# A half-product scheme in the feed-forward part: another order of the block products in the first pair of each quarter

### Which function is being tuned?

```python
hn = rmsnorm(x, norm2_g) * (1 + sc2) + sh2
x  = x + gt2 * (jnp.square(jax.nn.relu(hn @ w_ff1)) @ w_ff2)     # w_ff1 (1024, 4096), w_ff2 (4096, 1024)
modf = (c_act @ final_ada_w + final_ada_b)
shf, scf = jnp.split(modf, 2, axis=-1)
y = rmsnorm(x, final_norm_g) * (1 + scf) + shf
```

### What does the change do?

In the first pair of quarters 0 to 2 the products come in the order P1, P5, P2, P6, P3, P7, then P1 of the second pair, then P4 of the first. L12 and L22 of that pair are split one by one into slots of their own, S4 and S3 swap slots with them from pair to pair, and the high and low halves of R21 are made by themselves, ahead of R22 and T2. The snapshots and `z_add`s of ACT and DVE are reordered: the snapshot of P4 and the second residual of a pair move behind the start of the next pair, and T4 is summed later. The number of matmuls is unchanged. Apart from this, the first scaling of the output no longer waits for `shift_done`; VectorE's own wait for it ahead of the first use of the rows stays. `parts`, `operands` and `outputs` only give the counts that the semaphores reach under the new order.

```diff
+PRODUCTS = {"P1": ("L11", R11), "P5": ("S1", T1), "P6": ("S2", T2), "P3": ("S4", R22), "P7": ("S3", T3),
+            "P2": ("L12", R21), "P4": ("L22", T4)}
+ORDER = [(0, p) for p in ("P1", "P5", "P2", "P6", "P3", "P7")] + [(1, "P1"), (0, "P4")] + \
+        [(1, p) for p in ("P5", "P6", "P3", "P7", "P2", "P4")] + \
+        [(m, p) for m in (2, 3) for p in ("P1", "P5", "P6", "P3", "P7", "P2", "P4")]
...
+            out_bank = {"P5": BANK_C, "P3": BANK_C, "P2": BANK_A}.get(p, 2 * (m % 2))
+            pe.wait_ge(S["op_ready"], operands(q, m, name))
+            if p == "P1":
+                if m < 2:
+                    pe.wait_ge(S["bank_free"], ordinal(N_FF + 16 * q + 8) + 1 + m)
+                    pe.wait_ge(S["summed"], kept(N_FF + 16 * q + 8) + 1 + m)
                 else:
+                    pe.wait_ge(S["snapped"], 4 * (i - 1))
+            elif p == "P5" and m:
+                pe.wait_ge(S["z_added"], outputs(q, m - 1, "Z12"))
+            elif p == "P2" and m:
+                pe.wait_ge(S["z_added"], outputs(q, m - 1, "Z11"))
+            elif p == "P2":
+                pe.wait_ge(S["bank_free"], ordinal(n) + 2)
+                pe.wait_ge(S["summed"], kept(n) + 2)
+            elif p == "P6":
+                pe.wait_ge(S["snapped"], 4 * i + 1)
+            elif p == "P3":
+                pe.wait_ge(S["snapped"], 4 * i + 2)
+            elif p == "P7":
+                pe.wait_ge(S["snapped"], 4 * i + 3)
+            elif p == "P4":
+                pe.wait_ge(S["z_added"], outputs(q, m, "Z22"))
...
+                    pe.wait_ge(S["f_split"], 16 * q + 4 * k + {R11: 1, T1: 1, R21: 2, R22: 3, T2: 3, T3: 4, T4: 4}[op])
...
+            for m, p in ORDER:
+                block_product(q, m, p)
...
             else:
+                act.wait_ge(S["tmp_free"], N_FF + 16 * q + t - N_WA + 3)
+                AC(fo[:, 0, u, R21, :], rf[:, R21, :], ACT.Copy).then_inc(S["f_hi_done"], 1)
                 act.wait_ge(S["f_raw"], 12 * q + 3 * u + 2)
-                AC(fo[:, 0, u, R21:T2 + 1, :], rf[:, R21:T2 + 1, :], ACT.Copy).then_inc(S["f_hi_done"], 1)
+                AC(fo[:, 0, u, R22:T2 + 1, :], rf[:, R22:T2 + 1, :], ACT.Copy).then_inc(S["f_hi_done"], 1)
...
+                if q < 3 and t == 7:
+                    s43_hi(q, 0)
                 f_hi(q, t)
                 if q < 3:
-                    if b:
+                    if t == 4:
+                        first_hi(q, 0)
+                    if t == 5:
                         f_hi_late(q, t)
-                    if t >= 4:
-                        op_hi(q, 0, t - 4)
-
-        def snapshot(i, at, bank, out):
-
-            act.wait_ge(S["part_done"], 7 * i + at + 1)
-            AC(out, bank, ACT.Copy).then_inc(S["snapped"], 1)
+                        s12_hi(q, 0)
+                    elif t == 6:
+                        single_hi(q, "L12")
+                    elif t == 7:
+                        first_snapshots(q, 0, "P1")
+                        single_hi(q, "L22")
+                        f_hi_late(q, t)
+                        first_snapshots(q, 0, "P5")
...
         def ff2(q):
 
             for m in range(4):
-                i, n = pair_of(q, m), N_FF + 16 * q + 8 + 2 * m
-                chain, more = gp[:, 2 * (m % 2), 0:HALF], gp[:, BANK_C, 0:HALF]
-                act.wait_ge(S["tmp_free"], n - N_WA + 1)
-                snapshot(i, 0, chain, xp[:, 0, 0:HALF])
+                n = N_FF + 16 * q + 8 + 2 * m
+                if m:
+                    if m == 2:
+                        s43_hi(q, m)
+                    else:
+                        low_row_hi(q, m)
+                    snapshot(q, m - 1, "P4", gp[:, 2 * ((m - 1) % 2), 0:HALF], xp[:, 1, 0:HALF])
+                    first_snapshots(q, m, "P1")
                 if m < 3:
-                    op_hi(q, m + 1, 0)
-                act.wait_ge(S["tmp_free"], n - N_WA + 2)
-                snapshot(i, 1, more, xp[:, 1, HALF:T])
-                snapshot(i, 2, chain, xp[:, 0, HALF:T])
+                    first_hi(q, m + 1)
+                if m:
+                    first_snapshots(q, m, "P5")
+                snapshot(q, m, "P6", gp[:, 2 * (m % 2), 0:HALF], xp[:, 0, HALF:T])
                 if m < 3:
-                    op_hi(q, m + 1, 1)
+                    s12_hi(q, m + 1)
+                    if m == 1:
+                        low_row_hi(q, m + 1)
+                    else:
+                        s43_hi(q, m + 1)
                 else:
-                    act.wait_ge(S["part_done"], 7 * i + 5)
+                    act.wait_ge(S["part_done"], parts(q, 3, "P7"))
                     w_next(n + 2)
-                if m < 3:
-                    op_hi(q, m + 1, 2)
-                snapshot(i, 6, chain, xp[:, 1, 0:HALF])
-                if m < 3:
-                    op_hi(q, m + 1, 3)
-                else:
+                    snapshot(q, m, "P4", gp[:, 2 * (m % 2), 0:HALF], xp[:, 1, 0:HALF])
                     w_next(n + 3)
...
-            if t == 0:
-                act.wait_ge(S["shift_done"], 2)
...
                     f_sum(T2, R22, T1, "tmp_free", squared).then_inc(S["f_raw"], 1)
                     f_sum(T3, R22, R12, "tmp_free", squared)
-                    f_sum(T4, R21, T2, "f_raw", 12 * q + 3 * u + 2).then_inc(S["f_raw"], 1)
+                    dve.wait_ge(S["f_hi_done"], 16 * q + 4 * u + 2)
+                    TT(fo[:, 1, u, R21, :], rf[:, R21, :], fo[:, 0, u, R21, :].bitcast(F32), ALU.subtract)\
+                        .then_inc(S["f_split"], 1)
                     if t < 6:
                         lo_split(n + 2, (n + 2) % 4)
-                    dve.wait_ge(S["f_hi_done"], 12 * q + 3 * u + 2)
-                    f_lo(q, t, R21, T2 + 1)
-                    dve.wait_ge(S["f_hi_done"], 12 * q + 3 * u + 3)
+                    dve.wait_ge(S["f_hi_done"], 16 * q + 4 * u + 3)
+                    f_lo(q, t, R22, T2 + 1)
+                    f_sum(T4, R21, T2, "f_raw", 12 * q + 3 * u + 2).then_inc(S["f_raw"], 1)
+                    if t == 7:
+                        op_lo(q, 0, "S4")
+                    dve.wait_ge(S["f_hi_done"], 16 * q + 4 * u + 4)
                     f_lo(q, t, T3, T4 + 1)
                     if t == 7:
-                        op_lo(q, 0, 3)
+                        op_lo(q, 0, "L22", single=True)
...
         def ff2(q):
             for m in range(4):
                 i, n = pair_of(q, m), N_FF + 16 * q + 8 + 2 * m
                 chain, more, alone = (gp[:, x, 0:HALF] for x in (2 * (m % 2), BANK_C, BANK_A))
+                if m:
+                    op_lo(q, m, "S4" if m == 2 else "L12")
+                    dve.wait_ge(S["snapped"], 4 * i)
+                    add_residual(2 * m - 1, 1).then_inc(S["tmp_free"], 1)
                 if m < 3:
-                    dve.wait_ge(S["part_done"], 7 * i + 1)
-                    op_lo(q, m + 1, 0)
-                    op_sums(q, m + 1, 0)
+                    op_lo(q, m + 1, "L11")
+                    s12_sums(q, m + 1)
+                if m == 0:
+                    dve.wait_ge(S["snapped"], 4 * i + 1)
+                    z_add(q, m, "P2", alone, xp[:, 0, 0:HALF])
+                    s43_sums(q, m + 1)
                 dve.wait_ge(S["snapped"], 4 * i + 3)
-                z_add(i, 3, more, xp[:, 0, HALF:T])
+                z_add(q, m, "P3", more, xp[:, 0, HALF:T])
+                if m in (1, 2):
+                    s43_sums(q, m + 1)
                 if m < 3:
-                    op_sums(q, m + 1, 1)
-                z_add(i, 4, chain, xp[:, 1, HALF:T])
-                if m < 3:
-                    op_sums(q, m + 1, 2)
-                z_add(i, 5, alone, xp[:, 0, 0:HALF])
+                    op_lo(q, m + 1, "S1")
+                z_add(q, m, "P7", chain, xp[:, 1, HALF:T])
                 if m == 3:
                     lo_split(n + 2, (n + 2) % 4)
+                if m:
+                    z_add(q, m, "P2", alone, xp[:, 0, 0:HALF])
                 dve.wait_ge(S["z_added"], 3 * i + 3)
                 add_residual(2 * m, 0).then_inc(S["tmp_free"], 1)
                 if m < 3:
-                    op_lo(q, m + 1, 1)
-                dve.wait_ge(S["snapped"], 4 * i + 4)
-                add_residual(2 * m + 1, 1).then_inc(S["tmp_free"], 1)
-                if m < 3:
-                    op_lo(q, m + 1, 2)
-                    op_lo(q, m + 1, 3)
+                    op_lo(q, m + 1, "L12" if m == 1 else "S4")
                 else:
+                    dve.wait_ge(S["snapped"], 4 * i + 4)
+                    add_residual(2 * m + 1, 1).then_inc(S["tmp_free"], 1)
                     lo_split(n + 3, (n + 3) % 4)
```

More of the change, by code:

```diff
@@ L57, with parts, operands, outputs @@
 TILE_ORDER = (0, 4, 1, 5, 2, 6, 3, 7)
-PRODUCTS = ((4, R11), (5, T1), (6, T2), (0, R22), (1, T3), (2, R21), (3, T4))
-BANK_C, BANK_A = 1, 3
+PRODUCTS = {"P1": ("L11", R11), "P5": ("S1", T1), "P6": ("S2", T2), "P3": ("S4", R22), "P7": ("S3", T3),
[3 more added lines that the diff above has]
```

(194 more changed lines are left out.)

4 lines of the change are left out of this document (3 added, 1 removed).

### Where does the old version spend its time?

The page is one execution under the profiler, slowest core; times in us unless marked ns, Lnnn a source line. Parts: engine busy times, 40 slices in busy tenths (PEclk is TensorE's granted clock), DMA queues, the critical chain, the costliest instruction groups (busy, mean ns, idle before and its releaser), DMA issues.

```text
span 1246.4 us, 24815 instructions
## 1 busy us (share of the span) xinstructions
PE 1206.3 (97%) x10375; PEld 1151.1 (92%) x10375; DVE 806.6 (65%) x1231; ACT 473.5 (38%) x828; POOL 119.7 (10%) x282
## 2 busy tenths in 40 slices
PE   6999999999999999999999999999999899899987
PEld 3899999989999999989999999889999899899987
DVE  4686776445564554635959994577757767775444
ACT  3584443222232232315243333454434434443344
POOL 4111112102012020011100001000000000000020
PEclk8999999999999999999999999999899899899998
DMA  9732322212222122226855559312243232233412
GB/s 320 235 83 79 85 79 84 67 46 69 75 71 61 52 69 57 75 71 191 249 161 152 162 194 343 95 36 67 75 112 85 67 103 74 63 99 89 133 40 76
DMA packets 181568, 135.46 MB, mean 109 GB/s; under 512 B 4554, under 2 KB 168876, under 8 KB 180184
## 3 DMA queue, kind: packets, MB, share of 16 engines
q1 hardware_dynamic: 174228, 105.36, 29.3%
q0 software_dynamic: 6976, 28.48, 6.9%
q10 hardware_dynamic: 260, 0.10, 0.0%
HBM read 128.02 MB, written 5.90 MB: 107 GB/s over the span
## 4 chain that ended last, share of the span: by engine, by line
PE 91%; DVE 2%; DMA 2%; issue 2%; ACT 1%; SPq 1%; POOL 0%; POOLq 0%; DVEq 0%; ACTq 0%
PE gp L677 14%; PE gp L678 13%; PE gp L679 13%; PE gp L682 10%; PE gp L681 10%; PE gp L670 8%; PE gp L1125 4%; PE gp L1127 4%; PE gp L1128 4%; PE dp L918 2%; PE dp L928 1%; DMA ada_w<-in_ada_w 1%; PE dp L985 1%; PE dp L951 1%; PE dp L970 1%
## 5 line engine op out<-in xcount | busy, mean ns | idle before, releaser
L677 PE MATMUL gp<-a_pair,w_hi 128*128 128x384 f32 x832 | 291.6, 350 | 5.3 <-DVE w_lo L1718 3.3
L678 PE MATMUL gp<-a_pair,w_hi 128*128 128x384 f32 x832 | 281.1, 338 | 0.0
L679 PE MATMUL gp<-a_pair,w_hi 128*128 128x384 f32 x832 | 280.4, 337 | 0.0
L682 PE MATMUL gp<-a_pair,w_lo 128*128 128x288 f32 x832 | 246.2, 296 | 0.0
L681 PE MATMUL gp<-a_pair,w_lo 128*128 128x288 f32 x832 | 244.4, 294 | 0.0
L1718 DVE TENSOR_TENSOR w_lo<-w_raw,w_hi 128x1024 fp32r<-128x1024 f32 x136 | 167.6, 1232 | 55.3 <-ACT w_hi L1229 55.1
L677 PEld LDWEIGHTS gp<-a_pair,w_hi 128*128 128x128 f32 x832 | 156.4, 188 | 17.7 <-issue 7.2
L1383 ACT ACTIVATE xp<-gp 128x576 f32<-128x576 f32 x89 | 57.9, 651 | 288.1 <-PE gp L682 260.6
L678 PEld LDWEIGHTS gp<-a_pair,w_hi 128*128 128x128 f32 x832 | 157.0, 189 | 0.2 <-issue 0.2
L681 PEld LDWEIGHTS gp<-a_pair,w_lo 128*128 128x128 f32 x832 | 157.0, 189 | 0.0
L679 PEld LDWEIGHTS gp<-a_pair,w_hi 128*128 128x128 f32 x832 | 156.8, 188 | 0.0
(11 more groups left out here) (363 smaller groups left out, 2087.5 us busy)
## 6 DMA issues: line engine op xcount, KB each, us to landing
w_raw<-in_w_in SPq DMA_DIRECT2D x72, 512.0 KB, 3.8
w_raw<-in_w_ff SPq DMA_DIRECT2D x64, 512.0 KB, 4.2
ada_half<-in_ada_w POOLq DMA_DIRECT2D x32, 512.0 KB, 4.4
ada_w<-in_ada_w SPq DMA_DIRECT2D x16, 512.0 KB, 9.9
w_raw<-in_w_a_out SPq DMA_DIRECT2D x8, 512.0 KB, 4.7
w_raw<-in_w_b_out SPq DMA_DIRECT2D x8, 512.0 KB, 4.5
w_raw<-in_w_o SPq DMA_DIRECT2D x8, 512.0 KB, 5.6
fin_vu<-in_final_ada_w POOLq DMA_DIRECT2D x4, 1024.0 KB, 18.6
```

Of the source, the lines that this page charges most:

```text
L677: T_.matmul(front, w_hi[:, b, k, :], hi[:, 0:CUT], start=first, stop=False)
L678: T_.matmul(front, w_hi[:, b, k, :], lo[:, 0:CUT], start=False, stop=last)
L679: T_.matmul(both.rearrange("p (e c) -> p e c", e=2)[:, :, REST // 2:HALF], w_hi[:, b, k, :], both_halves[:, :, CUT:T], start=first, stop=last)
L682: return T_.matmul(back[:, REST:REST + HALF], w_lo[:, b, k, :], hi[:, HALF:T], start=False, stop=last, skip_group_check=True)
```

### How fast was the old version?

| | |
|---|---|
| time, median of 3 runs | 1246.94 us (1243.59 to 1247.87) |
| profiled execution: time, span | 1248.19 us, 1246.4 us |
| mean granted TensorE clock | 0.981 |
| PE busy | 1206.3 us, 97% |
| DVE busy | 806.6 us, 65% |
| ACT busy | 473.5 us, 38% |
| POOL busy | 119.7 us, 10% |
| chain that ended last | PE 91%, DVE 2%, DMA 2%, issue 2%, ACT 1% |

### What was predicted before the run?

TensorE, busy 97% of the span, was taken to bound the kernel. Gains of 5 us at the end plus 3 x 2.5 us in the quarters, 12.5 us, gave 1234 us, 8 times in 10 between 1226 and 1242 us.

### Faster or slower?

New time over old: 0.988, so faster.

| | before | after |
|---|---|---|
| time, median | 1246.76 us (1243.59 to 1247.87, 4 runs) | 1231.28 us (1230.71 to 1232.03, 4 runs) |
| profiled execution: time, span | 1248.19, 1246.4 us | 1232.03, 1230.3 us |
| mean granted TensorE clock | 0.981 | 0.991 |
| PE busy | 1206.3 us | 1197.9 us |
| DVE busy | 806.6 us | 808.2 us |

The ratio of the times is 0.988 with a 95% interval of 0.9861 to 0.9899: the kernel is 15.5 us faster. TensorE runs the same 10375 matmuls in 8.4 us less busy time, since fewer of them run at half clock. The rest of the gain is time in which it no longer stands.

The account below looks back on a forecast made before the run.

Parts of the forecast that it names:

- 5 us for the end of the kernel: At the first transpose of the output: the 3.2 us stop and the half clock behind it would be given back whole.
- 3 x 2.5 us for the quarters: Each of three quarters keeps about 2.5 us of its 6.2 us after new stops and part of the clock lost again.
- The forecast's 1.9 us for the clock: Behind the stop at the first transpose of the output, half clock loses 15 matmuls, 1.9 us.
- The step that failed: In the quarters, P2, needing little of the last feature tile, fills TensorE's stop between P5 and P6, 11.5 us over three.
- The new wait at P4: First pair's P4 waits for P7's addition; TensorE has some 4.5 us of work to cover it, so about 2.4 us stop.
- 6.9 us of VectorE's work: Sums, additions and splits from L22 through P7's addition, behind VectorE's last feature split: 8 x 0.69 + 3 x 0.45 us.
- The forecast's 0.4 us of waits in the second pair: At the late snapshots of the second pair, TensorE would newly stop for some 0.4 us.
- the 6.2 us that a quarter lost before: Per quarter before the change: about 3.8 us stopped between P5 and P6 plus 2.4 us at half clock.
- 2.8 us for new waits: Per quarter: a new stop of about 2.4 us at P4 and some 0.4 us at the second pair's late snapshots.
- 0.9 us for clock lost again: Per quarter: part of the clock lost again with the new stops, leaving about 2.5 us of the 6.2 us.
- The strongest way to the other side: New stops at P4 and second pair's P6 and P3 each lower the clock; a quarter loses about 9 us; 1250 us.

### Why the time was forecast and the cause was not

The time fell from 1246.8 to 1231.3 us, within the range of 1226 to 1242 us and 2.7 us below the 1234 us forecast. The sum had two terms, 5 us for the end of the kernel and 3 x 2.5 us for the quarters; the second rested on a step that was wrong.

**The end, forecast at 5 us, measured 5.3 us.** TensorE's stop of 3.2 us at the first transpose and the half clock behind it came from ScalarE's wait for the shift rows. With that wait alone put back into the changed kernel the end took 64.7 us instead of 59.7 us and the kernel 1236.5 us. The forecast's 1.9 us for the clock was a little high: it counted the 15 matmuls lost against the 32 that 4 us of the quarters hold, while at the end a window at full clock holds 26 to 29 (an estimate of 1.4 to 1.7 us).

**The step that failed: that P2, needing little of the last feature tile, fills the stop.** P2 does lie where the stop was, but it is too short to fill it, and the stop goes without it. In the changed kernel with ScalarE's old queue around the last feature tile put back (VectorE's left as changed), P2 waited 0.4 us in each quarter and P6 behind it still 1.5 us: P2's 12 matmuls are 1.6 us of work, the stop was 3.6 to 4.2 us. That kernel took 1234.7 us, its quarters 307.9 us. With the old product order put back and all else of the change kept, the kernel took 1232.1 us and its quarters 304.3 us, P6 waited 0.8 us in a quarter, and the clock stayed up. The kernel before with its own product order, its wait for the shift rows, and only two moves in the queues of ScalarE and VectorE took 1231.7 us; the three quarters fell from 313.7 to 298.2 us, more than the whole change gained there (303.0 us). So the main cause of the gain in the quarters is that ScalarE and VectorE hand over sooner around the last feature tile: the tile is evacuated ahead of the halves of S4 and S3, and the snapshot of P1 is taken ahead of the last high halves, of T3 and T4 and of the weights, that stood before it. Either move alone shortened the stop to 2.1 to 2.2 us (2.6 us once) and the quarters by 10.4 to 11.0 us. The product order can do a part of the same work, 5.8 us of the 10.6 us where ScalarE's moves are missing, but adds only 1.3 us to them.

The forecast took the stop as the time that the last tile's features need. It never asked which of P6's waits ended last. The trace of before had the answer: the snapshot of P1 ended at 977.33 us, P6 started at 977.43 us, and the snapshot's data had been ready before 973.44 us, when P5's last matmul started. ScalarE, 38% busy, took its instructions in the order of the program: the snapshot started at 976.94 us, behind three that stood ahead of it. The Trainium skill, in "TensorE: Matmul & The Clock Gate", section "Architectural detail: the array is 16× 32×32, not 1× 128×128", says that the queues of ScalarE and VectorE are strictly first in, first out, and this trace agrees. That the time still came out near the forecast is luck in part: the gain that the forecast gave to P2 came from two moves in the same change that it did not price.

**The new wait at P4, forecast at 2.4 us in each quarter, measured 1.3, 2.0 and 1.5 us.** Its place and its cause were right: P4 of the first pair starts 0.1 us after the addition to P7's snapshot, which stands on VectorE behind the next pair's sums and S1 halves. Its size was off because 6.9 us of VectorE's work were added up from single durations, while neighbouring instructions overlap in the trace: most operations of 0.68 us are followed by the next 0.60 us after their start, and the same list took 6.0 us in the first quarter, from 873.99 to 880.03 us. In the second quarter three small operations of another calculation stand in the list, and it took 6.6 us. The forecast's 0.4 us of waits in the second pair became 0.8 us in a quarter, in the second and third pair. The wait at P4 is also why the change gains less in the quarters than the two queue moves alone, as far as the traces tell; no run moved that addition by itself. With the two moves alone VectorE adds to P7's snapshot before the S1 halves, and all listed waits of the products are 2.5 us instead of 7.0 us.

**The clock.** Of the 6.2 us that a quarter lost before, the forecast took off 2.8 us for new waits and 0.9 us for clock lost again. In the profiled run none was lost: the granted clock stayed at 1.00 across waits of 1.3 to 2.0 us. With 2.3 us of waits and no loss of the clock a quarter gained 10.6 / 3 = 3.5 us instead of 2.5 us. The strongest way to the other side, new stops that each bring the clock down and a time of 1250 us, was not met for the same reason.

What stays open: the two queue moves together with the lifted wait for the shift rows were not run. By the two spans, 15.4 us and 5.3 us less, an estimate is 1246 - 21 = about 1226 us.

### What carries over to other kernels?

When an engine stops, read which of its waits ended last before asking for work to fill the stop: an instruction that ends just before the engine starts again (here 0.1 us) is the first to suspect, and if its input had long been ready, it stands too late in its own engine's queue. A run that moves it alone tells. An engine that is 38% busy can hold up one that is 97% busy by the order of its instructions alone. A wait that the program places earlier than the data's first use (here the shift rows) costs the whole chain behind it, and a stop of a few microseconds is worth more than its length when the clock falls with it.

### What did the runs show of the hardware?

- Behind a stop of 3.6 to 4.2 us TensorE ran at half clock (granted 0.50, 1.2 GHz) every time, three of three in the kernel before, and behind the stop of 3.1 to 3.3 us at the first transpose in all five kernels that have it. With stops of 2.1 to 2.6 us, six in two kernels, the granted clock behind them fell in two (0.57 and 0.60 in a window of 4 us, in the second quarter of either kernel) and stayed at 1.00 in four. With the changed kernel's waits of 1.3 to 2.0 us it stayed at 1.00 in three of three. In the changed kernel with ScalarE's old queue each quarter has a wait of 0.4 us inside P2 and, three matmuls later, one of 1.5 us; the clock fell behind one of the three (0.58 in the window). So kernels with equal stops differ by quarter. A fall cost 22 matmuls in 8 us behind a long stop, and 12 in 4 us (20 against 32) behind one of the short ones, about 1.6 us at 0.13 us each.
- The clock differs between executions of one kernel too: seven of the kernel before took 1243.57 to 1247.77 us at mean granted clocks of 0.987 to 0.981. The counts above come from one execution of each kernel.
- The releaser that the profile names for a wait on several semaphores was wrong or missing at the places that mattered. The stop before P6 was put down to "issue", though the snapshot of P1 ended just 0.1 us before the restart, and the wait at P4 to the low halves of S1, though the addition to P7's snapshot ended 0.4 us later. The Trainium skill, in "Perfetto Trace Analysis", section "Identifying Dependency Chains", notes that instructions that wait on several engines may have separate semaphore instructions inserted ahead of them. The trace of before has 21 such entries on TensorE's weight-load queue at the line of the product function that waits for the split features.
